# Moving a fifth expert group from the routed stretch into the value stage of a decoder block

## The diff under test

The late groups are five, so the early ones are 11. The route that group 11 held is done in group 3 instead. Groups 8 to 10 leave only 48 of the 64 places per token half in the doubled table, and the rest is padded with zeros. ScalarE's units, 12 in the first of these groups, come to 10 instead of 7 in each later one. Rows are put at chosen steps from step 1 on: 7 rows with one buffer (there were two from the start), 11 more up to step 58, and the other 142 evenly over the steps 60 to 245. The first batch of weights is split ahead of step 0 instead of after step 1. GpSimd no longer waits for eight batches of weights before the first row. Some buffers move, and the last square root takes its epsilon from a tile of its own.

```diff
-LATE = tuple(range(GROUPS - 4, GROUPS))
+LATE = tuple(range(GROUPS - 5, GROUPS))
 EARLY = LATE[0]
 LATE_ROWS = 2 * PTOP * len(LATE)
-LATE_STEP = 30
+LATE_ALONE = (1, 6, 11, 16, 21, 26, 31)
+LATE_PAIRED = (33, 36, 38, 41, 43, 46, 48, 51, 53, 56, 58)
 TILES_GROW = {48: 24}
-ROWS_GROW = {17: 16, 36: 24}
+ROWS_GROW = {len(LATE_ALONE): 8, 18: 16, 19: 16}
-EARLY_PAIRS = (EARLY - PEER_H) * PTOP
-assert 2 * EARLY_PAIRS == P
+EARLY_PAIRS = P // 2
+PADDED = slice(EARLY * PTOP, PEER_H * PTOP + EARLY_PAIRS)
-UNITS_A_GROUP = 7
+UNITS_A_GROUP = 10
...
-row_place, row_back = places(LATE_ROWS, 2, ROWS_GROW)
+row_place, row_back = places(LATE_ROWS, 1, ROWS_GROW)
...
     def late_at(n):
-        first = LATE_STEP + 2 * PTOP
-        span = STEPS - 2 * PER_BATCH - first - 6
+        ahead = LATE_ALONE + LATE_PAIRED
+        first, rest = ahead[-1] + 2, LATE_ROWS - len(ahead)
+        span = STEPS - 2 * PER_BATCH - 2 - first
         if n < first:
-            return [m for m in range(PTOP) if LATE_STEP + 2 * m == n]
-        return [m for m in range(PTOP, LATE_ROWS) if first + span * (m - PTOP) // (LATE_ROWS - PTOP) == n]
+            return [ahead.index(n)] if n in ahead else []
+        return [m for m in range(len(ahead), LATE_ROWS) if first + span * (m - len(ahead)) // rest == n]
...
-        pool.wait_ge(sem("e_split"), 8)
+        pool.wait_ge(sem("rows_by_vector"), OCTETS)
+        pool.wait_ge(sem("cols_by_pool"), OCTETS - COLS_BY_VECTOR)
+        pool.wait_ge(sem("gate_exped"), GROUPS)
...
             if m in ROWS_GROW:
                 pool.wait_ge(sem("e_split"), ROWS_GROW[m])
-            elif m >= 2:
+            elif m >= 1:
                 pool.wait_ge(sem("late_used"), m - row_back[m] + 1)
...
+        weights_high(0)
         for n in range(STEPS):
             value_high(n)
-            if n == 1:
-                weights_high(0)
...
             if lo > 0:
+                link(dve.memset(w_all[:, PADDED], 0.0), dve.memset(w_all[:, PADDED.stop + (EARLY - PEER_H) * PTOP:], 0.0))
                 dve.tensor_tensor(w_all[:, twice], w_all[:, at], gates_all[:, at], ALU.mult)
...
             if m == PTOP:
-                dve.wait_ge(sem("e_split"), 16)
+                dve.wait_ge(sem("e_split"), 8)
                 dve.tensor_scalar(late_sum, row, w, None, ALU.mult).then_inc(sem("late_used"), 1)
...
             if g == PEER_H:
-                dve.tensor_copy(isel_all[:, :, EARLY * PTOP:], isel_all[:, :, PEER_H * PTOP:EARLY * PTOP]
+                link(dve.memset(isel_all[:, :, PADDED], 0.0))
+                dve.tensor_copy(isel_all[:, :, PADDED.stop:], isel_all[:, :, PEER_H * PTOP:PADDED.stop]
                                 ).then_inc(sem("doubled"), 1)
...
+        weights_low(0)
         for n in range(STEPS):
             if n % PER_BATCH == 3 and n // PER_BATCH + 1 < NKEYS // BATCH:
                 weights_low(n // PER_BATCH + 1)
             value_low(n)
-            if n == 1:
-                weights_low(0)
             for m in late_at(n):
                 late_step(m)
```

More of the change, by code:

```diff
@@ L65 @@
 HALF = UNITS // 2
-EARLY_PAIRS = (EARLY - PEER_H) * PTOP
-assert 2 * EARLY_PAIRS == P
+EARLY_PAIRS = P // 2
+PADDED = slice(EARLY * PTOP, PEER_H * PTOP + EARLY_PAIRS)
+assert (EARLY - PEER_H) * PTOP <= EARLY_PAIRS
 OCTETS = HALF // 2
@@ L282, in hybrid_block @@
     spread = sb("spread", [TT, NKEYS, P], RAW)
-    late_row = [sb(f"late_row{n}", [D], at) for n, at in enumerate((RAW, RAW + 64 * K, RAW + 72 * K, RAW + 16 * K))]
-    late_sum = sb("late_sum", [D], RAW + 8 * K)
+    late_row = [sb(f"late_row{n}", [D], at) for n, at in enumerate((SML + 4 * C_MASK, RAW, RAW + 72 * K, RAW + 8 * K))]
+    late_sum = sb("late_sum", [D], RAW + 64 * K)
     row_hot = sb("row_hot", [ROWS_HELD, UNIT, NKEYS], MRG)
@@ L316, in hybrid_block @@
     chosen = sb("chosen", [2, PTOP, PTOP], R + 2 * K)
-    idx_all = sb("idx_all", [GROUPS * PTOP], s1 + K + 384, U32)
-    gates_all = sb("gates_all", [GROUPS * PTOP], s1 + 2 * K + 384)
+    idx_all = sb("idx_all", [GROUPS * PTOP], s1 + 9 * K, U32)
+    gates_all = sb("gates_all", [GROUPS * PTOP], s1 + 7 * K + 384)
     s0 = s1 + 3 * K + 384
@@ L334, in hybrid_block @@
     isel_late = sb("isel_late", [2, PTOP], s2 + 480)
-    dots = sb("dots", [EARLY * PTOP], s1)
+    dots = sb("dots", [EARLY * PTOP], s1 + 10 * K + 64)
     gate_sums = sb("gate_sums", [GROUPS], s2 + 160)
     gate_parts = sb("gate_parts", [GROUPS], s2 + 224)
-    assert base + s2 + 608 <= nc.sbuf_usable_end
+    eps = sb("eps", [1], s1 + 10 * K)
+    assert s2 + 608 <= s1 + 9 * K and base + s1 + 11 * K <= nc.sbuf_usable_end
+    assert SML + 4 * C_MASK + 4 * D <= s1 + 4 * K + 384
     ident = consts[:, C_IDENT:C_IDENT + P]
@@ L795, in _ @@
         act.activation(stat[:, 4:5], ones[:, 0:1], ACT.Sqrt)
+        act.wait_ge(sem("consts_landed"), 16)
+        act.activation(eps, const(EPSC), ACT.Copy)
         copy_in(act, "x", hT, range(5))
@@ L1255, in _ @@
         act.wait_ge(sem("out_summed"), 1)
-        act.activation(stat[:, 6:8], stat[:, 6:8], ACT.Sqrt, scale=1.0 / D, bias=const(EPSC)).then_inc(sem("out_root"), 1)
+        act.activation(stat[:, 6:8], stat[:, 6:8], ACT.Sqrt, scale=1.0 / D, bias=eps).then_inc(sem("out_root"), 1)
     @block.tensor
```

## What the kernel has to compute

```python
def peer_ffn(xn, wq, sub_keys, u_tab, v_tab):          # 256 tokens, D = 2048, 8 heads
    q = (xn @ wq).reshape(B, S, 8, 2, 128)
    s = jnp.einsum('bshpd,hpnd->bshpn', q, sub_keys)
    top_v, top_i = lax.top_k(s, 16)
    cand = (top_v[..., 0, :, None] + top_v[..., 1, None, :]).reshape(B, S, 8, 256)
    cand_v, cand_i = lax.top_k(cand, 16)
    experts = i1 * 128 + i2                            # i1, i2 looked up in top_i by cand_i
    gates = softmax(cand_v)
    act = gelu(einsum('td,tkd->tk', x, u_tab[experts]))   # tables are 16384 x 2048 float32
    return einsum('tk,tkd->td', gates * act, v_tab[experts])
h = h + peer_ffn(...)
return rms_norm(h, norm_final_g)
```

## Where the time went without the edit

| | |
|---|---|
| time, median of 3 runs | 2824.9 us (2822.78 to 2829.67) |
| profiled execution | 2819.92 us, span 2818.2 us |
| VectorE busy | 2091.9 us (74%) |
| TensorE busy | 2302.0 us (82%) |
| ScalarE busy | 1235.5 us (44%) |
| GpSimd busy | 703.0 us (25%) |
| HBM read | 725.66 MB |

### Profiler output for the unedited kernel

The page is one execution under the profiler, slowest core; times in us unless marked ns, Lnnn a source line. Parts: engine busy times, 40 slices in busy tenths (PEclk is TensorE's granted clock), DMA queues, the critical chain, the costliest instruction groups (busy, mean ns, idle before and its releaser), DMA issues.

```text
span 2818.2 us, 39707 instructions
## 1 busy us (share of the span) xinstructions
PE 2302.0 (82%) x14809; PEld 2089.1 (74%) x14809; DVE 2091.9 (74%) x2718; ACT 1235.5 (44%) x1871; POOL 703.0 (25%) x394
## 2 busy tenths in 40 slices
PE   7999999999999999999999000013389999999998
PEld 6989999999999888899799000013268877877776
DVE  6786456665645755754469999999966899999995
ACT  3554544444544443443454000159854434444443
POOL 0000000000000100010004786878841234434330
PEclk9999999999999999999999555555599999999999
DMA  7444565555565555554459997999837999999994
GB/s 209 150 140 131 174 184 166 157 155 150 162 197 164 177 189 189 182 182 142 135 194 346 391 398 306 393 406 389 336 135 262 374 398 416 422 422 422 421 418 169
DMA packets 325176, 729.37 MB, mean 259 GB/s; under 512 B 23256, under 2 KB 265136, under 8 KB 267072
## 3 DMA queue, kind: packets, MB, share of 16 engines
q1 hardware_dynamic: 277648, 386.18, 41.1%
q0 software_dynamic: 46912, 340.81, 30.2%
q10 hardware_dynamic: 496, 0.84, 0.1%
HBM read 725.66 MB, written 2.10 MB: 258 GB/s over the span
## 4 chain that ended last, share of the span: by engine, by line
PE 60%; DVE 23%; DMA 9%; issue 4%; ACT 1%; POOL 1%; SPq 1%; DVEq 0%; ACTq 0%; POOLq 0%
PE bank L400 32%; DVE b_u_ring L2054 13%; PE bank L1611 12%; PE bank L423 8%; DMA b_late_row<-in_peer_v,b_idx_all 5%; DMA b_late_row<-in_peer_u,b_idx_all 4%; PE bank L424 4%; DVE b_w_both L382 1%; DVE b_v_lo L2106 1%; PE bank L1396 1%; DVE b_late_sum L2131 1%; SPq L657 1%; DVE b_late_row L2122 1%; PE bank L1482 1%; DVE b_rstd L461 1%
## 5 line engine op out<-in xcount | busy, mean ns | idle before, releaser
L382 DVE TENSOR_TENSOR b_w_both<-b_raw,b_w_both 128x1024 fp32r<-128x1024 f32 x464 | 569.4, 1245 | 466.0 <-ACT b_w_both L377 464.9
L377 ACT ACTIVATE b_w_both<-b_raw 128x1024 fp32r<-128x1024 f32 x464 | 484.7, 1057 | 586.4 <-PE bank L400 391.9
L400 PE MATMUL bank<-b_act_both,b_w_both 128*128 128x256 f32 x4224 | 518.3, 285 | 6.8 <-DVE b_w_both L382 6.8
L400 PEld LDWEIGHTS bank<-b_act_both,b_w_both 128*128 128x128 f32 x4224 | 512.2, 193 | 9.7 <-DVE b_w_both L382 4.8
L1179 ACT ACTIVATE b_v_hi<-b_v_raw 128x1024 fp32r<-128x1024 f32 x256 | 271.9, 1062 | 418.8 <-PE bank L1611 337.6
L749 POOL DMA_INDIRECT b_u_ring<-in_peer_u,b_idx_all x192 | 416.7, 2170 | 152.9 <-DVE b_dots L2054 76.2
L2054 DVE CUSTOM_DVE_ANT_0 b_u_ring<-b_u_ring,b_xnN 128x2048 f32<-128x2048 f32 x192 | 436.8, 2280 | 0.0
L400 PE MATMUL bank<-b_att_both,b_w_both 128*128 128x256 f32 x3072 | 375.2, 284 | 0.0
L400 PEld LDWEIGHTS bank<-b_att_both,b_w_both 128*128 128x128 f32 x3072 | 371.8, 193 | 0.6 <-issue 0.3
L2106 DVE TENSOR_TENSOR b_v_lo<-b_v_raw,b_v_hi 128x1024 fp32r<-128x1024 f32 x256 | 307.8, 1220 | 72.9 <-ACT b_v_hi L1179 72.9
L1611 PE MATMUL bank<-b_v_hi,b_e_hi 128*128 128x512 f32 x1024 | 317.8, 392 | 1.7 <-DVE b_e_lo L2111 1.7
(11 more groups left out here) (326 smaller groups left out, 2736.7 us busy)
## 6 DMA issues: line engine op xcount, KB each, us to landing
b_v_raw<-in_peer_v SPq DMA_DIRECT2D x128, 1024.0 KB
b_raw<-in_w_in SPq DMA_DIRECT2D x208, 512.0 KB, 4.3
b_raw<-in_w_proj_dsa SPq DMA_DIRECT2D x32, 512.0 KB, 3.5
b_raw<-in_w_proj_gla SPq DMA_DIRECT2D x32, 512.0 KB, 3.5
b_raw<-in_w_xk SPq DMA_DIRECT2D x32, 512.0 KB, 4.6
b_raw<-in_w_out SPq DMA_DIRECT2D x32, 512.0 KB, 4.3
b_raw<-in_w_xv SPq DMA_DIRECT2D x32, 512.0 KB, 4.4
b_raw<-in_w_xq SPq DMA_DIRECT2D x32, 512.0 KB, 4.6
```

The lines of the kernel that those rows point to most:

```text
L377: act.activation(w_hi[:, q], raw[:, UQ * c + q], ACT.Copy).then_inc(w_high, 1)
L382: dve.tensor_tensor(w_lo[:, q], raw[:, UQ * c + q], w_hi[:, q].bitcast(F32), ALU.subtract).then_inc(w_split, 1)
L400: mm = pe.matmul(proj[c][:, n], lhs, rhs, start=(q == 0 and n == 0 and k == 0 and t == 0), stop=(q == UQ - 1 and k == UK - 1 and t == 2), ...
```

## On the chip

New time over old: 1.0181, so slower.

The changed kernel takes 2875.39 us (median of 4 runs, 2873.36 to 2877.23), 50.5 us more than before: a ratio of 1.0181, 95% interval 1.0162 to 1.0200. That is slower, as forecast, but 23 us above the forecast and 3 us beyond the end of the range. The profiled execution's span is 2875.5 us.

What follows compares the result with a forecast made beforehand. The prediction took VectorE and DMA together to bound the value stage and ScalarE to limit the routed stretch's saving. It summed 2825 + 48 (longer value stage) - 21 (routed saving) = 2852 us, range 2826 to 2872.

Steps and rivals of the forecast that it cites:

- VectorE and DMA both set the value stage's pace: Value stage, later part: both engines were taken as full, VectorE 97.08 of 100 us and DMA 1.01, so added rows lengthen it.
- The prices of VectorE's operations: Value stage: 32 more row steps, 16 dots of 2.29 and 16 sums of 2.35 us, or 74 us of VectorE.
- The size of the value stage's growth: Value stage, 186 later steps: 3.14 us each against a mean of about 2.85, some 45 to 55 us longer; 48 summed.
- 15 to 25 us of the 36.5 are really gained: Routed stretch before the value stage: 36.5 us of dots go, but the table work waits for ScalarE, still marking 32 units.
- The sum: Whole kernel: 2825 + 48 - 21 = 2852 us, slower; chance of slower 0.78.
- The strongest way to the other side: Both stretches: ScalarE hides behind the dots, all 36.5 us are gained, the value stage grows by only 25 us: 2813 us.

## Looking back

### Why the prediction was right in direction and outside its range

The main cause. The fifth group puts 32 more row steps into the value stage, and the bytes they gather cost more there than the group saves in the routed stretch. With the change made but these 32 steps left out the kernel took 2799.11 us, 0.8% less than before (ratio 0.9919); with them it took 2875.39, 1.8% more. In the steps 60 to 240 one step of the changed kernel took 3.193 us with the DMA at 422 GB/s; halving VectorE's work on the rows left it at 3.188 us and the whole at 2875.70, while halving the gathered bytes brought 3.025 us and 2844.63. So the DMA sets that pace. The size agrees: 32 rows of 1.05 MB at 422 GB/s are an estimated 79.5 us, and with them the value stage took 78.7 us more than without (783.9 against 705.2). Whether memory or the DMA engines end at 422 GB/s, no run separates.

- "VectorE and DMA both set the value stage's pace": half right. VectorE needs 3.02 us a step (measured with half the bytes, where it was 99.96% busy), and the DMA 3.19. The higher one sets the time and the other costs nothing; the 95% on VectorE is no more than its 3.02 us of work in a step of 3.19. The windows of 50 us or more in which the DMA share stands at 1.01 read 414 to 423 GB/s. The Trainium skill, "HBM Reference", section "Specifications (TRN2)", gives about 425 GB/s for a core that streams alone, and the traces agree: no window of 50 us or more that was read goes above it.
- The prices of VectorE's operations were right: 2.29 and 2.35 us were forecast, 2.286 and 2.346 measured. The Trainium skill, "VectorE: DVE Perf Modes", section "The TRN2 errata — SBUF-src ops pay a fixed extra latency per instruction", gives (N + 151) / 0.96 ns for a float32 `tensor_tensor` add, which as an estimate is 1224 ns for 1024 elements and 2291 ns for 2048; the trace has 1219 for the low halves, which are `tensor_tensor` subtractions, and 2286 for the dots, another operation that comes out close.
- The size of the value stage's growth was taken as 45 to 55 us, less a little for the earlier buffers, 48 in the sum. It was 60.0 us (723.9 to 783.9). The bytes and the rate were right; the subtraction was not. From the new step's floor of 3.14 us (1.32 MB over 422 GB/s) the forecast took the old step's measured mean of 2.85, not its floor of 2.79. Both kernels run about 2% above their floors in the steps 60 to 240 (2.854 and 3.193 us): floor against floor is 0.35 us a step or 65 us over 186 steps, mean against mean 0.34 or 63, and the first 60 steps gave 3.7 back. At equal rows the new pacing, buffers and first weights did give back 18.7 us, but the 32 rows cost 78.7 where the forecast of 48 would have left 48 + 18.7 = 67 for them.
- "15 to 25 us of the 36.5 are really gained" in the routed stretch: the step that failed most in proportion. It was 10.2 us. The mechanism was right: ScalarE still marks 32 units, and its last unit came 26 us after the last dot. Two amounts were off. First, the route that moved to the fourth group is not free there: each group covers one route with its dots, and the extra ones stand alone at 8.5 us each (1694.7 to 1703.2 us). A group with its covered route lasts 42.1 us (1762.4 to 1804.5 us), so the dots could give only 42.1 - 8.5 = 33.6 us. ScalarE began its units about that much later as well; with ten units a group it lost little time waiting between groups, and its last copy came 554.8 us after the first route, against 554.6 before: it had not moved at all. Second, what still follows ScalarE was counted as GpSimd's 16 us of columns. From the last copy to the first value matmul it took 32.5 us (2042.6 to 2075.1): the weights of the second half, 16 octets and the seeding of the sums wait for ScalarE too. Before, these were 42.9 us (2037.5 to 2080.4), and that difference is the whole gain. With ScalarE's marking made 28 us lighter the saving was 34.0 us, all that the dots could give, and the kernel took 2853.77 us: ScalarE's marking was what hid the rest.
- The sum: 2825 + 60 - 10 = 2875, with 2.6 us of overlap between the two stretches left out. Both terms erred to the same side by 11 to 12 us, which carried the time 3 us past the range's 2872. The forecast that it would be slower, and why, held.
- The strongest way to the other side (all 36.5 us gained, the stage longer by only 25) failed on both counts. Even with ScalarE out of the way the stage was 59.7 us longer.
- Nor is it just where the rows are put. With 24 instead of 18 rows before step 60 the later steps fell to 3.129 us, but the first 60 rose from 161.8 to 175.1, since with one or two buffers VectorE now waited 24.9 us there for rows that had not landed: 2877.82 us.

### What to carry to other kernels

Before moving work between stages, write down for the stage that receives it the bytes of one step over the bandwidth that its full windows show, next to each engine's time for the step: the largest sets the pace, and a busy share of 95% does not name it. Take floor from floor or mean from mean, never one from the other. A saving in a stretch counts only up to the next worker's end, so follow that worker at its rate per unit from its new start. Serial work that one group hides behind its own dots comes into the open when two of them fall into one group.

### What the runs showed that was not expected

Taking half of VectorE's late work away (95% busy to 70%) did not move the time at all (2875.70 against 2875.39 us), although it had seemed within a few per cent of the limit. A row of 1 MB that is gathered while the DMA is full took 11.8 to 16.1 us to land (median 13.4 in the 100 us from 2400, with 25 gathers), so as an estimate 3.4 of the four buffers are waiting for their rows at any time. And the new pacing and buffers alone, with the old number of rows, made the value stage 18.7 us shorter: at about the same 422 GB/s from 2400 us on, the largest single part came between the steps 60 and 100 (122.8 to 114.7 us), where four row buffers now are there from step 60 and not only after 24 batches of weights. No run separates the causes: the new pacing also puts about five to six rows fewer into the steps 60 to 240 (0.59 instead of 0.62 a step), which at 422 GB/s is an estimated 14 us by itself.
